# Weights stationary and frames streaming for the SSM input, with the frames shuffled between partitions by DMA

## The diff under test

The roles turn round: the 512 columns of the SSM weights, unscaled, stay as stationary operand (`u0` to `u3` of the dense stream), and the frames stream past, 512 tokens at a time in four batches. The norm's gain is put on the frames by ScalarE and VectorE while they split them, into `hh` and `hl`, which now hold a whole batch. The products come out with channels on the partitions and are multiplied by the frames' inverse roots, broadcast by TensorE. The bias is added by ScalarE. Eight transfers per batch move 16 channels of each token of a chunk to their partitions in `uT`, without the transposes. The last batch is fully normalised, and its last 480 - 32 columns with the sample's 32 serve v, k, q as well. The Toeplitz kernel is stored once and shifted when it is read. The transposes of the B powers stand inside the second batch, and the Toeplitz rows inside the third.

```diff
-            def frames_tile(t):
-                o = take(pe, f"u{t}")
-                pe.wait_ge(E["x_split"], t + 1)
-                xh, xl = [kt8(p) for p in x_parts(t)]
...
-                    mm = three(o, (xh[:, k, :], xl[:, k, :]), (wh, wl), k == 0, k == KT - 1)
+            def frames(b, *ks):
+                for k in ks:
...
+                    pe.wait_ge(E["part_lo"], 8 * b + k + 1)
+                    hi, lo = w_u(k)
+                    for a in range(4):
...
+                        mm = three(o, (hi[:, at], lo[:, at]), (hh[:, k, 0:TOK], hl[:, k, 0:TOK]), k == 0, k == KT - 1)
...
-            def bias_row():
...
-            def turn_inputs(b):
...
+            def frame_rows(b):
+                o = take(pe, f"nb{b}")
+                pe.wait_ge(E["frame_diag"], b + 1)
+                pe.matmul(o, ones[:, :], frame_diag.rearrange("p t n -> p (t n)"), start=True, stop=True)\
+                    .then_inc(fills(f"nb{b}"), 1)
...
+            frames(0, *range(KT))
+            frame_squares(0)
+            frame_rows(0)
+            for k in range(4):
+                frames(1, k)
+                ada_pair(4 + k)
             for n in range(8):
                 b_powers(n)
+            frames(1, 4, 5)
+            ada_turn(1)
+            frames(1, 6, 7)
+            frame_squares(1)
+            sample_inputs()
+            frame_rows(1)
+            frames(2, 0, 1)
+            frame_squares(2)
+            frames(2, 2)
+            frame_rows(2)
+            frames(2, 3)
+            frame_squares(3)
             for m in range(4):
                 toeplitz_rows(m)
...
+            frames(2, 4)
+            frame_rows(3)
+            frames(2, 5, 6, 7)
+            frames(3, 0, 1, 2)
             chunk_states(0)
+            frames(3, 3, 4, 5, 6, 7)
             chunk_states(1)
...
+            project("v", 0, W)
             chunk_states(2)
-            for i in range(4):
-                sample_inputs(i)
             turn_values()
             project("k", 0, W)
             project("q0")
             ada_pair(8)
             project("q1")
             ada_pair(9)
-            turn_inputs(3)
             chunk_states(3)
```

VectorE's split of the frames and their way out, and the shuffle, which SyncE issues between its loads:

```diff
+            def frame_lo(b, *ks):
+                for k in ks:
+                    dve.wait_ge(E["part_hi"], 8 * b + k + 1)
...
+                    dve.scalar_tensor_tensor(out=hl[:, k, 0:TOK], in0=x_in, scalar=by,
+                                             in1=hh[:, k, 0:TOK].bitcast(F32), op0=first_op, op1=ALU.subtract)\
+                        .then_inc(E["part_lo"], 1)
...
+            def frames_out(b):
...
+                    dve.tensor_tensor(uc[b][:, a, :].rearrange("p (j n) -> p j n", j=L),
+                                      bank(f"u{b}_{a}").rearrange("p (n j) -> p j n", j=L), frame_r, ALU.mult)\
+                        .then_inc(E["u_out"], 1)
...
+            def move_frames(b):
+                sp.wait_ge(E["u_ready"], 8 * (b + 1))
+                if b:
+                    sp.wait_ge(*filled(f"x{b - 1}_i1"))
...
+                for j in range(L):
+                    sp.dma_start(uT[CH * j:CH * j + CH, :, 0:NC],
+                                 uc[b][:, :, NC * j:NC * j + NC]).then_inc(E["u_moved"], 16)
...
+                elif (kind, i) == ("dense", INDEX["q2"]):
+                    store_c()
+                    move_frames(0)
+                    store_k()
+                    load_own()
+                    move_sample()
+                    move_frames(1)
+                elif (kind, i) == ("dense", INDEX["q3"]):
+                    move_frames(2)
+                elif (kind, i) == ("dense", INDEX["ga0"]):
+                    move_frames(3)
```

VectorE's program, where the parts of the frames alternate with the tables:

```diff
+            frame_lo(0, 0, 1)
...
+            frame_lo(0, 2, 3)
...
+            frame_lo(0, 4, 5)
             b_powers(0)
+            frame_lo(0, 6, 7)
+            add_frames(0)
+            add_sample()
+            frame_mean(0)
+            frame_lo(1, 0, 1)
+            frame_diagonal(0)
+            frame_lo(1, 2, 3)
+            frames_out(0)
+            sample_scale()
             b_powers(1)
...
+            frame_lo(1, 4, 5, 6, 7)
+            add_frames(1)
             c_first()
             c_powers(0, 0)
+            gather(1)
             c_powers(0, 1)
             c_powers(1, 0)
...
+            frame_lo(2, 0, 1, 2)
...
+            frames_out(1)
+            frame_lo(2, 4, 5, 6, 7)
+            add_frames(2)
+            frame_mean(2)
             c_powers(1, 1)
...
+            last_frames()
+            frames_out(2)
             last_tables()
...
             turn_states(0)
             recurrence(0)
             turn_states(1)
             recurrence(1)
```

More of the change, by code:

```diff
@@ L48 @@
 Y0 = NC - OWN // L - 1
+AT0 = TOK - PCOLS
+HCOLS = TOK + DEC + 2
+MID = (4, 5, 6)
+ALL = (4, 5, 6, 0, 1, 2, 3)
 SLOT = 1024
 NRAW = 5
-NX = 5
-NUT = 4
-WIDE = (0, 1, 2, 3, 4, 5, 6, 9, 10, 11, 12)
 NPAIR = 6
@@ L96, in slots @@
     for what in LOADS:
-        if what[0] == "cols" and what[1] in WIDE:
-            s = NRAW + WIDE.index(what[1])
+        if what[0] == "cols":
+            s = NRAW + what[1] % 4
         else:
             s, ring = ring % NRAW, ring + 1
-        count[s] = count.get(s, 0) + 1
+        count[s] = count.get(s, 0) + (L if what[0] == "intra" else 1)
         at[what] = (s, count[s], held.get(s))
@@ L128, in order, with frames, small, rest @@
     uses = []
[L129 to L133, removed]
+    def frames(b):
+        for a in range(4):
+            uses.append((f"u{b}_{a}", ("u_out", 4 * b + a + 1) if b < NB - 1 else ("u_ready", 8 * b + 2 * a + 2), (a,)))
+    def small(*names):
+        uses.extend((name, freed, MID) for name, freed in names)
+    def rest(*names):
+        uses.extend((name, freed, ALL) for name, freed in names)
+    state = [0]
     def states(b):
@@ L147, in order @@
[L147 to L152, removed]
+            state[0] += 1
@@ new lines, in states @@
+            out += [(f"x{b}_{r}{h}", ("x_turned", state[0])) for r in "ri"]
+        return out
+    turned = [(f"bp{n}", ("xin_set", n + 1)) for n in range(8)]
+    frames(0)
+    small(("ms0", ("frame_mean", 1)), ("nb0", ("rb_set", 1)), ("nbs", ("hs_scaled", 1)), *turned)
+    frames(1)
+    small(("ms1", ("frame_mean", 2)), ("su", ("su_out", 1)), ("nb1", ("rb_set", 2)))
+    frames(2)
+    small(("ms2", ("frame_mean", 3)), ("nb2", ("rb_set", 3)), ("ms3", ("frame_mean", 4)))
+    small(*[(f"tz{m}_{g}", ("kt_set", 2 * m + g + 1)) for m in range(4) for g in range(2)])
@@ L153, in order @@
+    small(("nb3", ("frame_scaled", 8)))
+    frames(3)
+    small(*states(0), *states(1))
+    rest(("v", ("v_copied", 1)), *states(2), ("vt", ("v_ready", 1)), ("vs", ("v_ready", 2)), ("k", ("cos_part", 1)))
+    rest(("q0", ("cos_part", 2)), ("q1", ("cos_part", 3)), *states(3))
+    rest(("q2", ("cos_part", 4)), ("q3", ("cos_part", 5)), *[(f"ga{i}", ("gate", i + 1)) for i in range(4)])
     scores = lambda t: [(f"s{t}_{j}", ("exped", 4 * t + j + 1)) for j in range(4)]
-    uses += scores(0) + [(f"y{a}", ("gelu", a + 1)) for a in range(8)]
+    rest(*scores(0), *[(f"y{a}", ("gelu", a + 1)) for a in range(8)])
@@ L482, in ada_pair @@
                     pe.wait_ge(E["mod_set"], part)
-                if m == 0 and part == 2:
-                    pe.wait_ge(E["scaled"], 16)
                 for i in (2 * n, 2 * n + 1):
@@ L522, in mean_squares @@
-            def mean_squares(g):
-                o = take(pe, f"ms{g}")
+            def frames(b, *ks):
+                for k in ks:
+                    if b == 0 and k % 2 == 0:
+                        pe.wait_ge(E["split"], k // 2 + 1)
+                    pe.wait_ge(E["part_lo"], 8 * b + k + 1)
+                    hi, lo = w_u(k)
+                    for a in range(4):
+                        o = take(pe, f"u{b}_{a}") if k == 0 else bank(f"u{b}_{a}")
+                        at = slice(P * a, P * a + P)
+                        mm = three(o, (hi[:, at], lo[:, at]), (hh[:, k, 0:TOK], hl[:, k, 0:TOK]), k == 0, k == KT - 1)
+                        if k == KT - 1:
+                            mm.then_inc(fills(f"u{b}_{a}"), 1)
+                    if k < KT - 1:
+                        mm.then_inc(E["k_used"], 1)
@@ L531, in bias_row @@
-            def bias_row():
-                pe.wait_ge(E["mod_set"], 2)
-                o = take(pe, "brow")
-                for k in range(KT):
-                    mm = pe.matmul(o, mods(0, 0, k, 0).to_broadcast([P, P]), kt8(fold_w[:, k // 2, :], 2)[:, k % 2, :],
-                                   start=(k == 0), stop=(k == KT - 1))
-                mm.then_inc(fills("brow"), 1)
+                if b == 0:
+                    pe.wait_ge(E["xs_summed"], 1)
+                    mm = pe.matmul(o[0:DEC, 4:5], sample_sum, ones[:, 0:1], start=True, stop=True,
+                                   skip_group_check=True)
@@ new lines, in frame_squares @@
+                mm.then_inc(fills(f"ms{b}"), 1)
+            def frame_rows(b):
```

(115 more changed lines are left out.)

804 lines of the change are left out of this document (326 added, 478 removed).

## What the kernel has to compute

```python
h = rms_norm(x, norm_g[layer]) * (1.0 + scale) + shift      # scale, shift, gate = c @ w_ada + b_ada
q, k, v, g_a, u, g_s = split(h @ w_in_even)
bu = einsum('gpc,btgc->btgp', bb, u)                        # 32 groups of 16 channels, 64 complex states each
h_t = abar * h_(t-1) + bu_t                                 # a scan over all 2048 tokens
y = einsum('gcp,btgp->btgc', c, h_t) + d * u
x = x + gate * (concat(attention * silu(g_a), glu(gelu(y)) * silu(g_s)) @ w_out_even)
```

## The kernel as it stood

| | |
|---|---|
| time, median of 3 runs | 623.46 us (617.76, 624.75, 623.46) |
| span of the profiled execution, slowest core (core 4) | 615.5 us |
| the lowest of the three runs, beside that span | 617.76 us |
| granted TensorE clock, core 4 | 0.853 |
| TensorE busy | 509.4 us, 83%, 3481 matmuls |
| VectorE busy | 327.1 us, 53% |
| ScalarE busy | 213.4 us, 35% |
| GpSimd busy | 277.0 us, 45% |
| bytes read from HBM | 81.65 MB |
| packets of DMA under 512 B, under 2 KB | 11172, 18116 |

### One profiled run, no edit

How to read it: one execution, slowest core, us unless ns; L and a number is a source line. 1 busy time by engine, 2 the same in 40 slices (tenths; PEclk the granted TensorE clock), 3 DMA queues, 4 the chain that set the end, 5 groups by cost and what they waited for, 6 DMA issues and landing times.

```text
span 615.5 us, 8950 instructions; the slowest of 8 cores (598.4 to 615.5 us)
## 1 busy us (share of the span) xinstructions
PE 509.4 (83%) x3481; PEld 425.5 (69%) x3483; DVE 327.1 (53%) x653; ACT 213.4 (35%) x397; POOL 277.0 (45%) x193
## 2 busy tenths in 40 slices
PE   2599966995859499929778999995979999999991
PEld 0276635884758388818666858674857999999890
DVE  6599899812584773716914186352243335234413
ACT  2451422722122161510234365142434343343520
POOL 4152422322425219574660111043844867888750
PEclk9999877785858678967979997697987999999996
DMA  7986727385850127354047733145752665445202
GB/s 226 286 286 183 176 35 212 62 182 119 219 136 18 53 49 237 111 171 140 34 163 194 257 105 103 68 135 208 268 178 94 233 242 185 138 171 172 69 1 91
DMA packets 39454, 92.48 MB, mean 150 GB/s; under 512 B 11172, under 2 KB 18116, under 8 KB 39268
## 3 DMA queue, kind: packets, MB, share of 16 engines
q1 hardware_dynamic: 31152, 81.15, 41.6%
q10 hardware_dynamic: 8260, 10.75, 7.7%
HBM read 81.65 MB, written 5.98 MB: 142 GB/s over the span
## 4 chain that ended last, share of the span: by engine, by line
PE 59%; DVE 18%; DMA 8%; POOL 5%; issue 4%; ACT 2%; SPq 1%; ACTq 1%; POOLq 0%; DVEq 0%
PE banks L506 14%; PE banks L507 13%; PE banks L508 13%; DVE ssm L1613 4%; PE banks L490 3%; PE banks L829 3%; DMA ssm_scratch<-kvr 3%; DMA raw<-in_ada 2%; PE banks L688 2%; DMA u_rows<-in_cols 2%; PE banks L603 2%; PE banks L561 1%; DVE ssm L1592 1%; PE banks L575 1%; PE banks L801 1%
## 5 line engine op out<-in xcount | busy, mean ns | idle before, releaser
L1272 POOL TENSOR_TENSOR pair<-raw,pair 128x1024 fp32r<-128x1024 f32 x66 | 157.9, 2414 | 141.6 <-ACT pair L873 141.6
L506 PE MATMUL banks<-hh,pair 128*128 128x288 f32 (+3 forms) x496 | 156.5, 315 | 14.4 <-DVE hl L1677 7.5
L507 PE MATMUL banks<-hl,pair 128*128 128x288 f32 (+3 forms) x496 | 152.6, 308 | 0.0
L508 PE MATMUL banks<-hh,pair 128*128 128x288 f32 (+3 forms) x496 | 151.9, 306 | 0.0
L506 PEld LDWEIGHTS banks<-hh,pair 128*128 128x128 f32 x496 | 96.8, 195 | 29.8 <-issue 10.2
L507 PEld LDWEIGHTS banks<-hl,pair 128*128 128x128 f32 x496 | 97.3, 196 | 0.6
L508 PEld LDWEIGHTS banks<-hh,pair 128*128 128x128 f32 x496 | 96.9, 195 | 0.5
L873 ACT ACTIVATE pair<-raw 128x1024 fp32r<-128x1024 f32 x66 | 67.9, 1054 | 56.3 <-DMA raw<-in_dense 53.4
L490 PE MATMUL banks<-raw,vecs 128*2 128x512 f32 x192 | 31.5, 740 | 25.8 <-DMA raw<-in_ada 25.8
L506 PE MATMUL banks<-pair 128*128 128x512 f32 x56 | 26.4, 471 | 11.9 <-ACT frames_mem L915 8.4
L506 PE MATMUL banks<-pair,hh 128*128 128x512 f32 x80 | 36.2, 452 | 0.0
(11 more groups left out here) (269 smaller groups left out, 936.9 us busy)
## 6 DMA issues: line engine op xcount, KB each, us to landing
raw<-in_dense SPq DMA_DIRECT2D x66, 512.0 KB, 4.8
raw<-in_ada SPq DMA_DIRECT2D x48, 512.0 KB, 5.7
u_rows<-frames_mem ACTq DMA_DIRECT2D x16, 256.0 KB, 5.0
raw<-ssm_scratch SPq DMA_DIRECT2D x8, 512.0 KB, 6.5
raw<-in_cols SPq DMA_DIRECT2D x5, 512.0 KB, 14.0
u_rows<-in_cols SPq DMA_DIRECT2D x4, 512.0 KB, 12.9
late<-in_fold SPq DMA_DIRECT2D x4, 512.0 KB, 10.3
late<-in_cols SPq DMA_DIRECT2D x4, 512.0 KB, 7.2
```

The costliest lines, as they stand in the source:

```text
L506: pe.matmul(o, ah, bh, start=first_, stop=False)
L507: pe.matmul(o, ah, bl, start=False, stop=False)
L508: return pe.matmul(o, al, bh, start=False, stop=last_)
L1272: pool.tensor_tensor(lo, slot(("dense", n)), hi.bitcast(F32), ALU.subtract)\
```

## On the chip

The kernel now needs 1.1% more time.

The changed kernel is slightly slower: 622.27 us (median of 20 runs) against 618.10 us for the kernel before in the same comparison, a ratio of 1.0109 with a 95% interval of 1.0079 to 1.0139.

A forecast was written before the change was run, and what follows sets the result against it. TensorE was taken as the first half's busiest engine, though not full: 20 us less work plus 10 us of waits returned minus 5 us for shuffles gives 25 us, so 623.5 us becomes about 598, range 578 to 622.

The forecast's parts named there:

- TensorE loses 28 us of transposes and shift row and gets 8 us of broadcasts; net 20 us less.: TensorE before the last chunk states: transposes and shift row go (28 us), four root broadcasts come (some 8); about 20 less.
- The frame products keep count and width.: TensorE's frame products in the first half: same count and width, so no change entered the sum for them.
- Half of the 21 us of waits between 100 and 200 us come back.: TensorE's waits, 100 to 200 us: longer stationary runs and tables inside the second batch give back half, 10 us.
- The shuffles cost 5 us: Input shuffles, 8 short-piece transfers per batch: partly hidden by the v, k, q0 and q1 products; 5 us charged.
- three shuffles bare, 48 us: Slow side: three late shuffles unhidden, about 16 us each, no wait back; 28 us lost, 651 us; slower by over 1% 0.12.
- The half after the states is unchanged, so it shifts as a whole.: Second half, after the last chunk states: unchanged, so the first half's 25 us gain reaches the end whole.

## Looking back

### Why the prediction was wrong

The forecast was 598 us, 25 us faster, from 578 to 622; the kernel came out 1.1% slower, a ratio of 1.0109, and its 622.27 us lie just outside the range as well.

**The main cause: the sum counted what TensorE gets rid of and left out what the new order adds.** Up to the third batch's chunk states 23.5 us of transposes, shift row and separate norm went. In their place came a first frame product 7.2 us later, the sample's products at 17.0 us (they took 6.3, and later), and 5.7 us of broadcasts; the frame and Toeplitz products grew by 6.8. Those states start at 242.0 us instead of 233.9. At the fourth batch's states, where the forecast had its whole gain, the kernel was 2.4 us ahead (276.7 against 279.1) and not 25, and behind the first scores it lost 9.1. (The start times are medians of the cores, the sums by group means.)

- *"TensorE loses 28 us of transposes and shift row and gets 8 us of broadcasts; net 20 us less."* The terms that were named were about right: the transposes and the row are gone, and the broadcasts cost 5.7 us. The step failed by what it left out. With the SSM weights stationary, the sample's 34 columns are streamed past every block of weights: 96 short matmuls, 17.0 us, where 24 long ones took 6.3. Each needs a load of 128 stationary columns first, and they followed at 113 ns at a granted clock of 1.00. But 3 to 5 us into them the grant fell to 0.50 (1.2 GHz) on every core, and the rest followed at 213 ns; some 6 of the 17.0 us are that. Turned round (34 columns stationary, 512 streamed) the same 24 steps took 5.6 us, the clock stayed at 2.4 GHz, and the third batch's states came 11.6 us earlier. The Trainium skill, on the page "TensorE: Matmul & The Clock Gate", section "LDWEIGHTS (loading the stationary operand)", says that a weight load's time goes by the number of its columns and not by its rows. As to columns the traces agree in direction and not in proportion: at a grant of 1.00 the loads of 128 columns took 192 ns, those of 34 columns 109 ns. No run here varied the rows alone.
- *"The frame products keep count and width."* They do, but took 106.2 us instead of 102.4, and the Toeplitz products 11.4 instead of 8.4. The traces show the clock under both: 59 of 384 frame products ran at 1.2 GHz instead of 34, and the Toeplitz products ran at grants of 0.57 to 0.87. Where they had 1.00, in the kernel with a quarter of the sums, they took 7.6 us.
- *"Half of the 21 us of waits between 100 and 200 us come back."* They did not: 20.3 us of idle time are left there, and from the first frame product to the third batch's states it went only from 39.7 to 38.0 us. The sum of squares of a batch is now made by ScalarE and VectorE in turns over one buffer, 1.07 and 1.24 us each, and TensorE waits for it inside its program, 12.1 us in all on the slowest core (6.0 for the sums before). With three quarters of the squares and sums left out the kernel ran at 0.9906 of the kernel before, some 12.5 us better than the changed one. Up to the third batch's states 8.5 us less were idle, and 6.7 us less was work, because the clock stayed up behind the waits that were gone. Whether the turns or the amount of this work is what holds TensorE was not separated.
- *The start was not in the sum at all.* The new first load holds one of five slots until GpSimd has split it, so the modulation weights are late and the first frame product starts at 35.2 us instead of 28.0. With the modulation weights first, the kernel took 1.0011 of the time before (0.9978 to 1.0044): this alone undoes the loss, though not the missed gain.
- *"The shuffles cost 5 us", and the way to the slow side, "three shuffles bare, 48 us".* The slow side named the wrong suspect. With the last three shuffles left out the time did not fall (ratio 1.0130, interval 1.0072 to 1.0189, against 1.0109 with them). TensorE had waited 3.6 us for one of them, so they stood nearly hidden, and 5 us may have been a fair charge, but they are not what turned the sign.
- *"The half after the states is unchanged, so it shifts as a whole."* This failed too. The changed kernel was 2.4 us early at the first attention scores, 3.8 us late at the second and 6.7 at the end. The diff shifts the Toeplitz blocks as they are read, eight transfers a block, and SyncE issues them one by one, 4.9 us a block. The output products that wait for them took 20.2 us instead of 16.5, and with one transfer a block 17.0. Part of that is the clock (median grants 1.00, 0.84 and 0.95), but at a grant of 1.00 it was still 20.4 us with the pieces and 15.2 to 16.9 without. The first scores themselves took 7.9 us instead of 5.3: five of the 8 cores had a grant of 0.60 to 0.65 there, where six had 1.00 before. Why is not known; with the sample's products wide, or a quarter of the sums, the median was 5.3 us again. Another 2.9 us are lost between the second scores and the end. TensorE idles 17.0 us there in both kernels, so it is not a wait. In the changed kernel the cores with the lowest grants take longest (266 and 267 us at 0.89, 258 at 0.93); what causes that stays open.

Three edits together (modulation weights first, the sample's products wide, one load per Toeplitz block, the last two with wrong values) brought the kernel to 0.9754 (0.9660 to 0.9848) of the kernel before, some 22 us below the changed one. So about 15 of the 25 us that were forecast were within reach, less what right values would cost again, and they were lost in places that the forecast passed over: a small operand on the wrong side, a slot taken early, and a load cut in pieces.

### What to carry to other kernels

When two operands change roles, cost every user of the stationary one, also the small ones: count the matmuls and take the distance from one to the next, not the columns streamed. Read the granted clock beside each distance: a wait or a run of short matmuls can be followed by work at half the clock, so it costs more than its own length. In a kernel whose engines run fixed programs, compare for each buffer slot what now comes ahead of the old first load, and follow a batch's reduction as a chain of turns between two engines. Time that an engine's queue takes to issue transfers belongs in the sum when one load becomes eight.

### What the runs showed of the hardware

A transfer of 64 KB with a shifted row took SyncE 0.62 us to issue (4.94 us for eight), while one contiguous transfer of 512 KB took 0.33 to 0.43 us, and 0.57 right behind such pieces. The Trainium skill, on the page "DMA: Bandwidth & Descriptors", section "Issuing engines are not separate DMA queues", calls the time to initiate a transfer usually small relative to the transfer itself. For one piece the trace agrees: 0.62 us, against a median of 4.6 us from issue to landing. Eight in a row from one engine take as long as one needs to land.

A matmul that streams 34 columns past 128 stationary ones held TensorE 113 ns at a granted clock of 1.00 and 213 ns at 0.50; one that streams 512 past 34 stationary ones held it 231 ns at 1.00. At the same clock the second does 15 times the columns in twice the time.

On all 8 cores the granted clock fell from 1.00 to 0.50 within 3 to 5 us of the start of the 96 short matmuls, with TensorE busy without a gap just ahead of them. With the 24 wide ones in the same place it stayed at 1.00 through them, again on all 8 cores.

24,704 packets under 512 bytes (11,172 before) moved beside the kernel's loads. Without the three late shuffles 12,032 were left, and the time stayed the same within its interval.
